# One decoder step with sparse attention: near page's turn, column groups for the last 64 tokens, and the place of the list products

## The chip, the cores and the metric

The kernel runs on one core of a Trainium2 chip. Its engines work side by side, each in the order of its own instruction stream, and meet at semaphores only: TensorE (PE, with its weight loads as PEld), VectorE (DVE), ScalarE (ACT), GpSimd (POOL) and SyncE (SP), which issues most DMAs. The metric is the device time of one execution in microseconds (us), as the median of three runs. A lower number is better.

## The reference, cut to what matters

```python
# DEPTH 1, D_MODEL 1024, 1024 prompt tokens + 8 sequences x 8 new tokens over a paged cache of 4096
q, k, v, qi, ki, wi, bg, cg, h = project(rmsnorm(x, g_mix), w_in)
s = relu(einsum('bthd,bsd->bths', qi, ki)); scores = einsum('bths,bth->bts', s, wi) * INDEX_SCALE
idx = top_k(where(k_pos <= q_pos, scores, -inf), 256)          # 256 keys for each query
a = softmax(q . k[idx] * HEAD_DIM ** -0.5 + rel_bias) . v[idx] # 8 heads of 64
b = bg * conv3(cg * h)                                         # gated short convolution, 512 channels
x = x + concat([a, b]) @ w_out
x = x + square(relu(rmsnorm(x, g_mlp) @ w_up)) @ w_down        # 1024 -> 4096 -> 1024
y = rmsnorm(x, g_final)
```

The prompt's keys, values and indexer keys and the new tokens' ones are outputs too.

## The kernel before, in words

There are 1088 tokens: 1024 of the prompt and 64 of the samples (8 sequences of 8). They are cut into nine tiles of tokens (`TILES`); the first eight hold 128 tokens, the ninth the 64 sample tokens. `NT` is 9.

The work runs in stages. First the norm and the indexer's projections and scores; then the **projections** of values, queries and keys and of the three parts of the convolution mixer; then the **attention** in 16 sub-steps for each of the eight sample sequences, with the prompt's attention woven in; then the output projection; then the MLP, which is more than half of the time. All of it is written out by hand for each engine, in the order in which the engine does it. No scheduler moves anything.

**Projections.** `UNITS` lists them: a unit is one output tile, and PE works through the list. The part that matters here reads k5, kt4, k6, kt5, k7, kt6, k8, kt7, kt8, cg(0,0), cg(0,1), cg(0,2), h(0,0), h(0,1), and so on. A unit `k` of tile x multiplies the normalized tokens of the tile (`nT`, as weights) with the key weights (`slab`, 512 columns): 8 matmuls in float32, each of which the trace shows as two records. ACT copies the result to `krow`, and `kt` x turns these rows with four transposes on PE. So kt x waits for ACT's copy of k x. Units take psum banks in turn, six of them, so each waits for the copy of the unit six places earlier. A unit `cg`, `h` or `bg` is 24 matmuls (8 slices of the contraction, each in three products of high and low parts); it needs the low parts that DVE makes of tokens and weights (`low_part`), and the first, cg(0,0), needs the low part of weight group 0.

**Lists.** Between the units PE does small products for the lists of physical rows that the sample sequences gather. `key_bits` (16 matmuls, L1633) needs the chosen keys' mask, which DVE makes at the end of a long bit search (L2304). `key_counts` (two matmuls, L1640 and L1641) needs what DVE makes of the bits (L2339, L2341), and sums it over keys. DVE then turns the counts into positions (L2347 and after) and makes eight one-hot matrices (`one_hot`, L2366 to L2370), one for each sequence; for each PE does a `key_list` (32 matmuls, L1647) at a place that `LIST_AFTER` sets: the first after cg(0,1), the second after h(0,0). DVE's stream there is: four low parts of tokens (L2331), the bits (L2339), three more low parts of tokens, the low part of weight group 0 (L2333), the wait for the counts and the positions (L2347), one_hot(0), the low parts of token tiles 7 and 8 and of weight group 1, one_hot(1). cg(0,2) needs the low part of token tile 8, h(0,0) that of weight group 1. one_hot(1) writes where key_list(0) reads, so it waits for it (`oh_done`).

**Bit search of the prompt.** In the same stretch ACT does passes over the scores (`sign_pass`, L1211) between its copies, two or fewer behind each unit; each needs a candidate that POOL makes from the counts of the pass before (L949 to L962). ACT also makes the high parts (L1221, L1222, L1230).

**Attention.** PE, ACT and DVE each loop over the sub-steps u, and 16 of them belong to a sample sequence b. For the sample sequence PE turns two gathered pages of keys (`k_turn`, L1694, into banks 4 and 5) at even places and makes the logits of two pages (`k_logits`, L1712 and L1719, bank 6) at odd ones; `vals` (L1792) multiplies probabilities and gathered values. ACT copies bank 4 (L1260) and bank 5 (L1262) in `kt_evac`. The page right before the new tokens, the *near page*, is turned apart: `near_turn` (L1704, bank 4) needs bank 4 empty, so ACT's copy L1260 of the k_turn just ahead of it; ACT copies it in `near_evac` (L1268). It is done in sub-step u = 16b - 1, for b = 1 to 7 (b = 0 is ahead of the loop), and the next k_turn into bank 4, in sub-step 16b, waits for its copy. For the prompt, a pair of heads takes four sub-steps: `logits` (L1811, L1817), on DVE the sum with the bias and the maximum (L2505), on ACT the exponential (`exp`, L1282), on DVE the division (`scale`, L2525), then on PE the turn of the probabilities (`turn`, L1833), their copies (L1276, L2533) and `values` (L1851).

## Time and profile before

| | us |
|---|---|
| median of 3 runs | 1767.03 (1766.81 to 1767.19) |
| the profiled execution | 1766.39 |
| its span | 1764.6 |
| PE busy | 1682.9 |
| PE weight loads busy | 1417.7 |
| DVE busy | 844.6 |
| ACT busy | 696.9 |
| POOL busy | 583.5 |

The page of the profile gives busy times, the chain of work that ended last, and the costliest groups by line. A view of the trace asks for one stretch, line or engine. PE, PEld, DVE, ACT, POOL and SP are the engines; a releaser behind an arrow is what ended an idle time, and "issue" means that nothing shown was waited for. The granted clock (PEclk) is a share of full speed: 1.00 is 2.4 GHz and 0.50 is 1.2 GHz. Times are counted from the start of the span.

### The profile page before, as it was taken

The numbers are of one execution on the slowest core, as the hardware profiler recorded it, in microseconds if no ns is written. First come the engines' busy times: TensorE is split into PE (matmuls) and PEld (weight loads), VectorE is DVE, ScalarE is ACT, GpSimd is POOL, SyncE is SP. The second block draws the span as 40 slices with busy tenths as digits, with TensorE's granted clock in tenths as the row PEclk, the third lists the DMA queues.
The fourth block names the chain that finished last, engine by engine and source line by source line (L and its number), as shares of the span: only waits on it lengthen the run. The fifth ranks groups of instructions, "written<-read, shape, count | busy, mean of one in ns | idle before, by whom it ended". The sixth has DMA issues, their size and how long they took to land.

```text
span 1764.6 us, 29699 instructions
## 1 busy us (share of the span) xinstructions
PE 1682.9 (95%) x11356; PEld 1417.7 (80%) x11356; DVE 844.6 (48%) x2043; ACT 696.9 (39%) x1464; POOL 583.5 (33%) x715
## 2 busy tenths in 40 slices
PE   8999999999979888889899999999999999999998
PEld 6653554799956555555589999999999999999997
DVE  5583889987634444555564433223232323232424
ACT  4575877687155444434352222212121212122123
POOL 1100335368535666555312504022222222130400
PEclk8999999999989989999999999999999999999999
DMA  8211321135877655555730101020201111111102
GB/s 249 47 48 52 109 65 39 53 121 177 254 232 255 198 180 183 176 178 164 244 97 1 48 28 70 1 95 0 78 17 48 48 48 48 48 48 48 60 1 101
DMA packets 88619, 174.34 MB, mean 99 GB/s; under 512 B 10619, under 2 KB 38639, under 8 KB 88258
## 3 DMA queue, kind: packets, MB, share of 16 engines
q1 hardware_dynamic: 67138, 101.17, 17.4%
q0 software_dynamic: 21376, 71.75, 13.5%
q8 instruction: 68, 1.11, 0.3%
q14 instruction: 37, 0.30, 0.1%
HBM read 152.01 MB, written 20.88 MB: 98 GB/s over the span
## 4 chain that ended last, share of the span: by engine, by line
PE 84%; issue 7%; DVE 5%; ACT 2%; another core or an unknown queue 1%; DMA 1%; DVEq 0%; SPq 0%; ACTq 0%
PE psum L2027 7%; PE psum L2025 7%; PE psum L2014 7%; PE psum L2013 7%; PE psum L2015 7%; PE psum L2026 7%; PE psum L1540 3%; PE psum L1694 3%; PE psum L1811 3%; PE psum L1541 3%; PE psum L1542 3%; PE psum L1833 2%; PE psum L1719 2%; PE psum L1851 2%; PE psum L1792 2%
## 5 line engine op out<-in xcount | busy, mean ns | idle before, releaser
L2013 PE MATMUL psum<-n_hi,wup_hi 128*128 128x384 f32 (+1 forms) x768 | 251.0, 327 | 0.0
L2025 PE MATMUL psum<-h_hi,wdn_hi 128*128 128x384 f32 (+1 forms) x768 | 250.9, 327 | 0.0
L2015 PE MATMUL psum<-n_hi,wup_lo 128*128 128x384 f32 (+1 forms) x768 | 250.8, 327 | 0.0
L2014 PE MATMUL psum<-n_lo,wup_hi 128*128 128x384 f32 (+1 forms) x768 | 250.8, 327 | 0.0
L2027 PE MATMUL psum<-h_hi,wdn_lo 128*128 128x384 f32 (+1 forms) x768 | 250.2, 326 | 0.0
L2026 PE MATMUL psum<-h_lo,wdn_hi 128*128 128x384 f32 (+1 forms) x768 | 250.1, 326 | 0.0
L1364 ACT ACTIVATE hrelu<-psum 128x384 f32<-128x384 f32 (+1 forms) x96 | 45.4, 473 | 503.8 <-PE psum L2015 503.8
L2675 DVE TENSOR_TENSOR h_lo<-h_full,h_hi 128x384 fp32r<-128x384 f32 (+1 forms) x96 | 112.6, 1186 | 260.8 <-ACT h_hi L1372 250.8
L2680 DVE TENSOR_TENSOR x_region<-psum,x_region 128x384 f32<-128x384 f32 (+1 forms) x192 | 102.9, 536 | 252.6 <-PE psum L2027 251.6
L1035 POOL TENSOR_TENSOR wup_lo<-wup_full,wup_hi 128x4096 fp32r<-128x4096 f32 x8 | 72.6, 9070 | 386.5 <-ACT wup_hi L1340 386.5
L1211 ACT ACTIVATE arena<-x_region,arena 128x384 bf16<-128x384 f32 (+2 forms) x192 | 166.5, 872 | 6.2 <-POOL arena L962 6.2
L995 POOL DMA_INDIRECT arena<-in_cache_v,arena x128 | 124.7, 974 | 114.0 <-PE psum L1792 74.0
L2014 PEld LDWEIGHTS psum<-n_lo,wup_hi 128*128 128x128 f32 x768 | 144.2, 188 | 0.1
L2013 PEld LDWEIGHTS psum<-n_hi,wup_hi 128*128 128x128 f32 x768 | 144.2, 188 | 0.1
L2015 PEld LDWEIGHTS psum<-n_hi,wup_lo 128*128 128x128 f32 x768 | 144.2, 188 | 0.0
L2025 PEld LDWEIGHTS psum<-h_hi,wdn_hi 128*128 128x128 f32 x768 | 144.2, 188 | 0.0
L2026 PEld LDWEIGHTS psum<-h_lo,wdn_hi 128*128 128x128 f32 x768 | 144.2, 188 | 0.0
L2027 PEld LDWEIGHTS psum<-h_hi,wdn_lo 128*128 128x128 f32 x768 | 144.1, 188 | 0.0
L995 POOL DMA_INDIRECT arena<-in_cache_k,arena x96 | 97.3, 1013 | 73.9 <-PE psum L1694 45.2
L1276 ACT ACTIVATE arena<-psum 128x512 f32<-128x512 f32 (+3 forms) x64 | 33.1, 517 | 181.2 <-PE psum L1833 121.6
L1517 PE MATMUL psum<-arena 128*128 128x512 f32 (+1 forms) x224 | 99.6, 601 | 0.0
L1540 PE MATMUL psum<-nh_hi,slab_r 128*128 128x384 f32 (+1 forms) x288 | 95.1, 330 | 0.0
(348 smaller groups left out, 3249.0 us busy)
## 6 DMA issues: line engine op xcount, KB each, us to landing
wup_full<-in_w_up SPq DMA_DIRECT2D x8, 2048.0 KB, 7.7
wdn_full<-in_w_down SPq DMA_DIRECT2D x8, 2048.0 KB, 7.7
arena<-k_scratch SPq DMA_DIRECT2D x32, 256.0 KB
arena<-in_x_prompt SPq DMA_DIRECT2D x14, 512.0 KB, 8.8
arena<-in_w_in SPq DMA_DIRECT2D x3, 2048.0 KB
arena<-in_w_in SPq DMA_DIRECT2D x12, 512.0 KB
k_scratch<-arena SPq DMA_DIRECT2D x24, 256.0 KB
out<-arena SPq DMA_DIRECT2D x17, 256.0 KB, 9.0
```

Source lines behind the costliest of these rows:

```text
L995: pool.indirect_dma_start(ring[:, r % 4, kk, :], None, src, bass.IndirectOffsetOnAxis(ap=slotidx[:, c:c + 1], axis=0)).then_inc(ring_in[r ...
L1211: act.activation(signs[:, sign_at[s]:sign_at[s] + SEGW[s]], seg[s], ACT.Sign, bias=cand[:, s:s + 1], scale=-1.0, accum_out=cnt[:, s:s + 1] ...
L1517: i = pe.matmul(b[0:w, :], nT[:, k, o:o + w], slab[:, 1, k, :], start=(k == 0), stop=(k == KT - 1))
L1540: pe.matmul(b[:, 0:w], w_hi(g)[:, k, :], n_hi_, start=(k == 0), stop=False)
L2013: pe.matmul(b, wu_hi[:, k, col], n_hi[:, k, o:o + w], start=(k == 0), stop=False)
L2014: pe.matmul(b, wu_hi[:, k, col], n_lo[:, k, o:o + w], start=False, stop=False)
L2015: i = pe.matmul(b, wu_lo[:, k, col], n_hi[:, k, o:o + w], start=False, stop=(k == KT - 1))
L2025: pe.matmul(b, wd_hi[:, f, col], h_hi[:, hf, 0:w], start=(f == 0), stop=False)
L2026: pe.matmul(b, wd_hi[:, f, col], h_lo[:, hf, 0:w], start=False, stop=False)
L2027: i = pe.matmul(b, wd_lo[:, f, col], h_hi[:, hf, 0:w], start=False, stop=(f == 3))
L2675: dve.tensor_tensor(h_lo[:, hf, 0:w], h_full[:, hf, 0:w], h_hi[:, hf, 0:w], ALU.subtract).then_inc(h_ready, 1)
L2680: dve.tensor_tensor(xT[:, j, o:o + w], group_bank(u, last)[:, 0:w], xT[:, j, o:o + w], ALU.add).then_inc(y_done, 1)
```

## The change

Three things change. (1) On PE `near_turn` goes from its place ahead of `k_logits` to the end of the sub-step, behind `k_logits` and `vals`; on ACT `near_evac` goes behind the exponential `exp(p, 1)` of the sub-step. (2) For the ninth tile (64 tokens) the value and the key unit no longer do 8 matmuls of 512 columns into 64 psum partitions; they do 16 of 256 columns, the left half of the columns into partitions 0 to 63 and the right half into 64 to 127 of the same bank. ACT copies each half apart. (3) `key_bits` goes from behind k6 to behind k7, and `key_counts` from behind k7 to behind cg(0,0).

```diff
@@ ACT, unit(u); the key unit alike, into krow @@
-                    ins = act.activation(V[0:TILES[x][1], x, :], b[0:TILES[x][1], :], ACT.Copy)
+                    if x == NT - 1:
+                        act.activation(V[0:64, x, 0:256], b[0:64, 0:256], ACT.Copy)
+                        ins = act.activation(V[0:64, x, 256:512], b[64:128, 0:256], ACT.Copy)
+                    else:
+                        ins = act.activation(V[:, x, :], b, ACT.Copy)
...
@@ ACT, sub-steps @@
+                if t == 3 and 0 <= p < NPR:
+                    exp(p, 1)
                 if b < DB and x == 1:
                     near_evac(b)
-                if t == 3 and 0 <= p < NPR:
-                    exp(p, 1)
...
@@ PE, unit(u), kinds v and k @@
-                    for k in range(KT):
-                        i = pe.matmul(b[0:w, :], nT[:, k, o:o + w], slab[:, 1, k, :], start=(k == 0), stop=(k == KT - 1))
+                    if w < P:
+                        for k in range(KT):
+                            for e in range(2):
+                                i = pe.matmul(b[64 * e:64 * e + 64, 0:256], nT[:, k, o:o + w], slab[:, 1, k, 256 * e:256 * e + 256],
+                                              start=(k == 0), stop=(k == KT - 1), skip_group_check=True)
...
@@ PE, behind the units @@
-                if (kind, x) == ("k", 6):
+                if (kind, x) == ("k", NT - 2):
                     key_bits()
-                if (kind, x) == ("k", NT - 2):
+                if (kind, x) == ("cg", (0, 0)):
                     key_counts()
...
@@ PE, sub-steps @@
                     k_turn(b, x // 2)
-                if b < DB and x == 1:
-                    near_turn(b)
                 if u in FOLD:
...
                         pe.wait_ge(lg_taken[e], CHUNKS_TO[NPR])
+                b, x = divmod(u + KLEAD, SEQU)
+                if b < DB and x == 1:
+                    near_turn(b)
```

On PE, from k6 on, before: L1517 are the units k6, k7 and k8, L1522 their transposes, L1633 is `key_bits`, L1640 and L1641 are `key_counts`, L1540 begins cg(0,0).

```order
186 L1517 MATMUL psum<-arena 128x512 x8
187 L1633 MATMUL psum<-x_region,arena 128x16 x16
188 L1522 MATMUL psum<-arena 128x128 x4
189 L1517 MATMUL psum<-arena 128x512 x8
190 L1640 MATMUL psum<-x_region 128x256
191 L1641 MATMUL psum<-x_region 128x256
192 L1522 MATMUL psum<-arena 128x128 x4
193 L1517 MATMUL psum<-arena 64x512 x8
194 L1522 MATMUL psum<-arena 128x128 x4
195 L1522 MATMUL psum<-arena 128x64 x4
196 L1540 MATMUL psum<-nh_hi_53,slab_r 128x384
```

The same stretch now (all lines stand 14 lower in the file: L1531 and L1527 are the key units, L1536 the transposes, L1647 is `key_bits`, L1554 to L1556 are cg(0,0)).

```order
186 L1531 MATMUL psum<-arena 128x512 x8
187 L1536 MATMUL psum<-arena 128x128 x4
188 L1531 MATMUL psum<-arena 128x512 x8
189 L1647 MATMUL psum<-x_region,arena 128x16 x16
190 L1536 MATMUL psum<-arena 128x128 x4
191 L1527 MATMUL psum<-arena 64x256 x16
192 L1536 MATMUL psum<-arena 128x128 x4
193 L1536 MATMUL psum<-arena 128x64 x4
194 L1554 MATMUL psum<-nh_hi_53,slab_r 128x384
...
217 L1556 MATMUL psum<-nh_hi_54,slab_r 128x384
218 L1654 MATMUL psum<-x_region 128x256
219 L1655 MATMUL psum<-x_region 128x256
```

The bits stand one key tile later; the counts now stand behind the 24 matmuls of cg(0,0) and ahead of cg(0,1).

On PE in the attention, sub-step u = 31, before: L1694 is the k_turn ahead, L1704 the near page's turn, L1712 and L1719 `k_logits`, L1792 `vals`, L1851 the next sub-step.

```order
1168 L1694 MATMUL psum<-arena 128x128 x8
1169 L1704 MATMUL psum<-arena 128x128 x4
1170 L1712 MATMUL psum<-x_region,arena 128x128
1171 L1719 MATMUL psum<-arena 32x128 x8
1172 L1792 MATMUL psum<-arena 32x256 x4
1173 L1851 MATMUL psum<-arena 64x128 x4
```

And now (L1708 the k_turn, L1726 and L1733 `k_logits`, L1806 `vals`, L1718 the near page's turn, L1865 the next sub-step).

```order
1168 L1708 MATMUL psum<-arena 128x128 x8
1169 L1726 MATMUL psum<-x_region,arena 128x128
1170 L1733 MATMUL psum<-arena 32x128 x8
1171 L1806 MATMUL psum<-arena 32x256 x4
1172 L1718 MATMUL psum<-arena 128x128 x4
1173 L1865 MATMUL psum<-arena 64x128 x4
```

Thirteen matmuls now stand between the last transpose of the k_turn and the near page's turn; in u = 15 there are nine, since no `vals` stands there yet. DVE's stream is the same in both kernels.

## Rows read from the trace of the kernel before

**Rows 1.** The page: PE's busy share, and the chain that ended last.
```profile
PE 1682.9 (95%) x11356; PEld 1417.7 (80%) x11356; DVE 844.6 (48%) x2043; ACT 696.9 (39%) x1464; POOL 583.5 (33%) x715
...
PE 84%; issue 7%; DVE 5%; ACT 2%; another core or an unknown queue 1%; DMA 1%; DVEq 0%; SPq 0%; ACTq 0%
```

**Rows 2.** Waits of PE over the whole span: us in total, times, longest.
```profile
PE psum L1704 <- ACT arena L1260: 7.5, 6, 1.7
PE psum L1851 <- issue: 6.6, 15, 1.0
```

**Rows 3.** PE in order of time, projections: start, length, records, [idle before].
```profile
308.45 0.55 PE L1633 MATMUL psum<-x_region,arena 128*128 128x16 bf16 x16 [2.57 <-DVE arena L2304]
...
309.32 8.73 PE L1517 MATMUL psum<-arena 128*128 128x512 f32 x16
...
318.63 7.08 PE L1517 MATMUL psum<-arena 128*64 128x512 f32 x16
...
326.85 0.44 PE L1540 MATMUL psum<-nh_hi,slab_r 128*128 128x384 f32 x1
...
335.40 0.98 PE L1647 MATMUL psum<-arena 128*128 128x48 bf16 x32
...
344.00 0.98 PE L1647 MATMUL psum<-arena 128*128 128x48 bf16 x32
```

**Rows 4.** DVE in order of time, the same stretch.
```profile
315.17 0.66 DVE L2339 TENSOR_SCALAR x_region<-psum,arena 128x256 f32<-128x256 f32 x1
...
319.69 1.21 DVE L2333 TENSOR_TENSOR slab_r<-arena,slab_r 128x1024 fp32r<-128x1024 f32 x1
320.83 0.98 DVE L2347 TENSOR_TENSOR_SCAN x_region<-arena,psum 128x32 f32<-128x32 f32 x8
...
332.01 1.96 DVE L2331 TENSOR_TENSOR nh_lo<-arena,nh_hi 128x512 fp32r<-128x512 f32 x4
333.89 1.22 DVE L2333 TENSOR_TENSOR slab_r<-arena,slab_r 128x1024 fp32r<-128x1024 f32 x1
336.42 5.31 DVE L2366 TENSOR_SCALAR arena<-x_region 128x128 bf16<-128x128 bf16 x32 [1.31 <-PE psum L1647]
...
343.83 1.22 DVE L2333 TENSOR_TENSOR slab_r<-arena,slab_r 128x1024 fp32r<-128x1024 f32 x1
```

**Rows 5.** PE in order of time, attention: matmuls in two groups of 64 columns.
```profile
656.99 0.66 PE L1851 MATMUL psum<-arena 128*64 128x128 f32 x8
```

**Rows 6.** ACT in order of time, the same stretch.
```profile
310.52 0.58 ACT L1143 ACTIVATE arena<-psum 128x512 f32<-128x512 f32 x1
```

**Rows 7.** Busy time by stretch; the third value from the end is PEclk.
```profile
309.20:313.10 3.90, 3.90 (x8) 1.65 (x7) 3.76 (x11) 3.90 (x10) 3.21 (x10) 0.56 0.18 69
```

**Rows 8.** PE in order of time around the near page's turns.
```profile
512.66 0.63 PE L1704 MATMUL psum<-arena 128*128 128x128 f32 x4 [0.45 <-ACT arena L1260]
...
541.09 0.63 PE L1704 MATMUL psum<-arena 128*128 128x128 f32 x4 [1.47 <-ACT arena L1260]
541.55 0.22 PE L1712 MATMUL psum<-x_region,arena 128*128 128x128 bf16 x1
...
542.71 0.66 PE L1851 MATMUL psum<-arena 128*64 128x128 f32 x8
...
579.69 1.09 PE L1704 MATMUL psum<-arena 128*128 128x128 f32 x4 [2.62 <-issue]
...
684.62 0.86 PE L1704 MATMUL psum<-arena 128*128 128x128 f32 x4
...
739.18 0.63 PE L1704 MATMUL psum<-arena 128*128 128x128 f32 x4 [1.14 <-ACT arena L1260]
```

**Rows 9.** ACT in order of time around one of them.
```profile
540.35 0.59 ACT L1260 ACTIVATE arena<-psum 128x512 f32<-128x512 f32 x1
...
541.75 0.60 ACT L1268 ACTIVATE arena<-psum 128x512 f32<-128x512 f32 x1 [0.32 <-issue]
542.25 0.50 ACT L1282 ACTIVATE arena<-arena 128x256 f32<-128x256 f32 x1
```

More of the change, by code:

```diff
@@ L1142, in unit @@
                         act.wait_ge(kst[x % 2], 16 * (x // 2))
-                    ins = act.activation(krow[0:w, x % 2, :], b[0:w, :], ACT.Copy)
+                    if x == NT - 1:
+                        act.activation(krow[0:64, x % 2, 0:256], b[0:64, 0:256], ACT.Copy)
+                        ins = act.activation(krow[0:64, x % 2, 256:512], b[64:128, 0:256], ACT.Copy)
+                    else:
+                        ins = act.activation(krow[0:w, x % 2, :], b[0:w, :], ACT.Copy)
                 elif kind == "kt":
@@ L1515, in unit @@
                     o, w = TILES[x]
-                    for k in range(KT):
-                        i = pe.matmul(b[0:w, :], nT[:, k, o:o + w], slab[:, 1, k, :], start=(k == 0), stop=(k == KT - 1))
+                    if w < P:
[3 more added lines that the diff above has]
+                                              start=(k == 0), stop=(k == KT - 1), skip_group_check=True)
+                    else:
+                        for k in range(KT):
+                            i = pe.matmul(b[0:w, :], nT[:, k, o:o + w], slab[:, 1, k, :], start=(k == 0), stop=(k == KT - 1))
                 elif kind == "kt":
```

## The prediction

> **What bounds the kernel now.** I read the page first: PE is busy for 95% of the span and holds 84% of the chain that ended last [rows 1]. So time is won or lost only where PE stands still, runs at its lower clock, or has fewer columns to stream. Then I read PE's waits. They are small and scattered, and three of them touch the change: the near page's turn (L1704) waits for ACT's copy, 7.5 us in six places [rows 2] (one of them, 1.66 us, is b = 0 ahead of the loop, which isn't moved), and once more it idles 2.62 us with nothing named; and the bits (L1633) wait 2.57 us for the mask [rows 3]. Then the timelines of PE, DVE and ACT between 299 and 345 us, where the list products move, and of PE around the eight L1704. The reader is to see there that DVE has no idle time from 308 us until its wait of 1.31 us at 336.42 [rows 4], while PE's second key list starts at 344.00, right when DVE has made its operand (the row at 343.83 is DVE's next work) [rows 3, 4]. Both engines bound this stretch together.
>
> **The last 64 tokens in two column groups.** Before, a unit of 8 matmuls is 16 records of 512 columns, 7.08 us less the 0.2 us tail: 6.9 us [rows 3]. The nearest row for the new form is L1851, also 128 rows by 64 columns in two groups: eight records of 128 columns in 0.66 us, each some 0.27 long, so a start each 0.056 us, while one such record by itself streams 0.107 us (128 of the 512 columns that took 0.43). Two groups run side by side. Then 32 records of 256 columns take 16 x 0.214 = 3.4 us: 3.4 us less on PE for v8 and 3.4 for k8. The other end is no gain at all. ACT's second copy costs it some 0.2 us (0.58 for 512 columns [rows 6]) off the path.
>
> The trace shows the second group at no cost [rows 5]. The Trainium skill ("TensorE: Matmul & The Clock Gate", "Packing small matmuls — row/col tiling") says that a weight load overlaps running matmuls only where the row group differs. The two groups here share their rows, so by that rule the loads would stand bare and little of the 3.4 us would come. In this trace the loads of L1851 do hide. What it would make of the time is the third rival.
>
> **The bits behind k7.** Before, the wait of 2.57 us at 308.45 is followed by a granted clock of 0.56 from 309.2 to 313.1 [rows 7]: k7's row is 8.73 us long, 1.65 more than k8's 7.08 [rows 3], which has as many columns. k6 ended at 305.9 (308.45 - 2.57). With v8 shorter PE gets there 3.4 us earlier: k6 ends at 302.5, kt5 takes 0.4, k7 runs at full clock until 309.7. The mask is there at 308.3, so the bits wait for nothing and end at 310.1; DVE wants them at 315.17 [rows 4], so that is free. But kt6 needs ACT's copy of k6, which stands behind passes that POOL's candidates set and stays at 310.52 to 311.1 [rows 6]: about 1 us of idle. k8 runs 311.6 to 315.1. kt8 needs ACT's copy of k8, which comes behind copies and high parts, at about 318.4. And cg(0,0) needs the low part of weight group 0, which DVE ends at 320.83 [rows 4]. So all three savings (3.4 + 3.4 + 2.6 + 1.65) stop against DVE: cg(0,0) starts at 320.9 and not at 326.85 [rows 3], 5.9 us earlier.
>
> **The counts behind cg(0,0).** DVE waits for the counts right behind that low part; before it went on at 320.83 without a pause. Now the counts come after cg(0,0), which takes 4.25 us (326.85 to 331.1), and take 0.4 us more: DVE goes on at 325.5, 4.7 us later. From there the chain is DVE's: its work from 320.83 to 332.01 is 11.2 us, then 1.9 us of low parts, 1.2 us for weight group 1, then one_hot(1), 7.4 us (336.42 to 343.83) [rows 4]. Only the wait of 1.31 us falls away (the key list it waited for is done by then), so the second list's operand is ready at 343.83 + 4.7 - 1.3 = 347.2: PE's L1647 starts 3.3 us later than at 344.00. PE idles some 7 us ahead of its first L1647 (cg(0,1) ends at 329.8, the operand is there at 336.7). Idle of 2.6 us was enough for the lower clock in the row; here PE stands still 4.7 of 5.1 us ahead of cg(0,0) and 7 us ahead of the list. Each time I expect up to 1.7 us, as in k7. In cg(0,0) it delays the counts, so all of it counts; ahead of cg(0,2) part falls on slack. Both at full price give 6.2, none gives 3.3. I take 1.1, below one full price, because the clock may fall and come back while PE is idle: 4.4 us later at the second list. Behind it PE had no wait until 478 us and DVE has slack, so the delay stays.
>
> **The near page's turn.** It waited for L1260, which ended at 540.94 for the turn at 541.09 [rows 8, 9]. Now `k_logits` and `vals` stand in the wait. They take 542.71 - 541.55 = 1.16 us at full clock; the gain of a place is the smaller of wait and work. b = 1: 0.45. b = 2, 4, 6, 7 (waits 1.47, 1.63, 1.14, 1.14; one row of each kind shown): 1.16 + 1.16 + 1.14 + 1.14. b = 3: wait 2.62, and the turn, `k_logits` and `vals` took 3 us at the lower clock, 1.4 more than the 1.62 us from 541.09 to 542.71; work in the wait is then about 2.1. b = 5: no wait, 0. Sum 7.2 us. ACT's exponential comes 0.9 us earlier (542.25 against the end of L1262 at 541.4), which DVE's division needs to keep up. ACT's copy of the near page now ends at about 542.6, and the next transposes into bank 4 come 1.7 us behind the turn, at 543.2: no new wait. The first copies to be late would be those of b = 1, where they come 1.0 us behind; 0.2 us at most. How much of 7.2 stays is the open term. The next idle times are often unnamed ones ("issue", 6.6 us at L1851 alone [rows 2]), and if they end at a fixed time the gain goes into them. The bounds are 0 and 7.2, and below nothing by 1 us if stalls fall worse. I take 5.0, since no PE wait follows within the next sub-step in the places read.
>
> **The sum.** +4.4 - 5.0 = -0.6 us. The profiled execution took 1766.39 us, 1.8 over its span and 0.6 under the median of 1767.03. Against the median: 1766.4 us. The output projection and the MLP are untouched and have no waits of this size.
>
> **Rivals.** *Faster:* the near turn keeps all 7.2 us, some half-clock stretches of the attention go with the waits (3 us as at 579.69 instead of 2.1), and the counts cost the bare 3.3: -3.9 to -5, about 1762.8. For it: PE runs without a gap behind most of the turns. Against it: the unnamed idle times on the chain, 7% of the span.
>
> *Slower:* the late counts decide. DVE's positions and one-hot matrices start only when PE has done cg(0,0); PE then waits at L1647 and drops to 1.2 GHz; 4.4 to 6.2 us, and of the near turn's gain no more than 1 or 2 us stays because the next unnamed idle time takes it. +3.5 to +5, about 1771.0. It decides as soon as the delay at the second L1647 exceeds what the seven turns keep by 3.5 us. For it: DVE's stretch without idle time [rows 4].
>
> *The column groups bring nothing:* then k8 ends near 321 and cg(0,0) starts near 322, the counts come 6 us late instead of 4.7, PE idles less ahead of it and keeps its clock: +4.6 at the second list, so 1766.6. That is the page's rule above, and it would hardly show in the time.
>
> *The change doesn't do what it says:* near turn's wait only moves, since L1260 is as late as before and the work behind it too short; that is 0.3 us a place for b = 2 and is in the sum.
>
> **How the numbers follow.** The forecast (within 3.5 us of no change) has 0.42, with the third rival's 0.05 in it; faster 0.34; slower 0.24. A measurement of this kernel tells about 0.2%, 3.5 us, from no change. The bounds of the sum are 3.3 - 10 (if lower-clock stretches go as well) and 6.2 + 1; the range with 8 in 10 is 1761.0 to 1772.0. The likeliest case by itself spans 1763.5 to 1770.5.
>
> **What would show it.** L1527 (after) with 32 records in 3.6 us. L1647 (`key_bits`) without a wait. cg(0,0) starting at about 321, held by DVE's weight part. DVE idle some 4.7 us ahead of its scan. PE idle some 7 us ahead of its first key list, and the second key list at 347 to 350. In the attention, L1718 waiting under 0.5 us in most of the seven places. I am wrong if the scan does not wait, or if PE's other idle time in the attention changes by more than 4 us.

## The result, and the profile after

| | before | after |
|---|---|---|
| median of 26 runs each, us | 1767.28 | 1772.76 |
| profiled execution, us | 1766.39 | 1773.55 |
| its span, us | 1764.6 | 1771.8 |
| start of the last product of the projections (L1675, after L1689), us | 477.4 | 484.1 |
| start of the last value product of the attention (L1851, after L1865), us | 878.8 | 885.5 |

The ratio after to before is 1.0029, 95% interval 1.0019 to 1.0039: the change makes the kernel about 5 us slower, and not, as forecast, 0.6 us faster. Single executions of either kernel lie up to 4 to 8 us from the median, so small differences below rest on many executions and their interval, or on the time of one fixed row.

Two rows divide the profiled executions into three pieces. The last product of the projections is one, the last value product of the attention the other. From the one to the other it is 401.4 us in both kernels, and behind it 885.8 and 886.3 us. Of the 7.2 us between the two profiles 6.7 are there at the end of the projections already. The row of the kernel before, from the view of line L1675 (median and extremes of one, then first and last start):

```profile
L1675 PE MATMUL psum<-arena x4: 272/272/273, 477.4 to 477.7; 128*18 128x128 f32 x4
```

The same for the kernel after:

```profile
L1689 PE MATMUL psum<-arena x4: 272/272/273, 484.1 to 484.4; 128*18 128x128 f32 x4
```

The page of the kernel after answers [rows 1]:

```profile
PE 1681.1 (95%) x11388; PEld 1425.0 (80%) x11388; DVE 844.4 (48%) x2043; ACT 697.4 (39%) x1466; POOL 581.2 (33%) x715
...
PE 89%; DVE 3%; issue 2%; ACT 2%; another core or an unknown queue 2%; DMA 1%; SPq 0%; POOL 0%; DVEq 0%; ACTq 0%
```

PE has 32 more records and is busy 1.8 us less, in a span that is 7.2 us longer. So work did go away, and idle time came; slower work hides in the busy time. The page can't tell where; PE in order of time does, beside [rows 3]. In the kernel after, L1527 is the projection in column groups, L1647 the bits, L1536 the transposes of a key tile, L1554 cg, L1654 and L1655 the counts, and L1661 the key lists:

```profile
190.24 3.67 PE L1527 MATMUL psum<-arena 128*64 128x256 f32 x32
...
303.15 7.03 PE L1531 MATMUL psum<-arena 128*128 128x512 f32 x16
310.02 0.55 PE L1647 MATMUL psum<-x_region,arena 128*128 128x16 bf16 x16
...
310.99 3.67 PE L1527 MATMUL psum<-arena 128*64 128x256 f32 x32
...
315.63 0.43 PE L1536 MATMUL psum<-arena 64*128 64x64 f32 x4 [0.38 <-ACT arena L1149]
...
321.57 0.66 PE L1554 MATMUL psum<-nh_hi,slab_r 128*128 128x384 f32 x1 [5.51 <-issue]
...
328.26 0.28 PE L1654 MATMUL psum<-x_region 128*128 128x256 bf16 x1
...
340.05 1.46 PE L1661 MATMUL psum<-arena 128*128 128x48 bf16 x32 [7.20 <-DVE arena L2385]
...
350.68 0.97 PE L1661 MATMUL psum<-arena 128*128 128x48 bf16 x32
```

Up to 316 us every saving is there. Then PE stands still for 5.51 us ahead of cg(0,0) and for 7.20 us ahead of the first list, and the second list starts at 350.68 instead of 344.00. From there to the end of the projections nothing is made good: 6.7 us at either place. DVE in the same stretch, beside [rows 4]:

```profile
320.25 1.22 DVE L2348 TENSOR_TENSOR slab_r<-arena,slab_r 128x1024 fp32r<-128x1024 f32 x1
328.69 1.00 DVE L2362 TENSOR_TENSOR_SCAN x_region<-arena,psum 128x32 f32<-128x32 f32 x8 [7.22 <-PE psum L1655]
...
339.91 1.96 DVE L2346 TENSOR_TENSOR nh_lo<-arena,nh_hi 128x512 fp32r<-128x512 f32 x4
341.79 1.22 DVE L2348 TENSOR_TENSOR slab_r<-arena,slab_r 128x1024 fp32r<-128x1024 f32 x1
342.92 5.30 DVE L2381 TENSOR_SCALAR arena<-x_region 128x128 bf16<-128x128 bf16 x32
```

DVE waits 7.22 us for the counts, where it waited for nothing before. Its first one-hot matrices are done at 339.91 instead of 332.01, and 10.4 us of its own work later (3.0 us of low parts, then the matrices of the second list) PE gets the second list. Busy time by stretch of the kernel after (sum of stretch, then PE, PEld, DVE, ACT, POOL; the third value from the end is the granted clock, the next the DMA share):

```profile
317.00:321.00 4.00, 0.00 (x0) 0.00 (x0) 4.00 (x7) 0.94 (x1) 0.00 (x0) 0.89 1.05 280
321.00:325.00 4.00, 3.43 (x11) 3.46 (x12) 0.47 (x1) 0.00 (x0) 0.00 (x0) 0.50 0.52 130
325.00:329.00 4.00, 4.00 (x20) 3.83 (x19) 0.31 (x3) 0.54 (x2) 0.00 (x0) 0.76 0.00 0
337.00:341.00 4.00, 0.95 (x24) 0.95 (x25) 3.96 (x11) 0.00 (x0) 0.48 (x2) 0.52 0.00 0
341.00:345.00 4.00, 3.50 (x27) 3.39 (x25) 4.00 (x17) 0.00 (x0) 0.00 (x0) 0.63 0.01 4
```

The clock is at its lower level behind both idle times. cg(0,0), from 321.57 to the counts at 328.26, takes 6.7 us; before it took 4.25.

The attention ought to have given back 5 us, and didn't. Waits of PE between 515 and 900 us in the kernel after (us in total, times, longest; L1718 is the near page's turn, L1847 and L1708 other turns, L1865 the values, L1806 and L1733 the work put into the turn's wait):

```profile
PE psum L1847 <- issue: 9.1, 8, 2.3
PE psum L1847 <- ACT arena L1284: 8.3, 8, 2.7
PE psum L1865 <- issue: 5.4, 14, 1.0
...
PE psum L1708 <- issue: 2.9, 6, 0.7
PE psum L1733 <- issue: 2.7, 3, 1.0
PE psum L1718 <- ACT arena L1268: 2.3, 2, 2.0
...
PE psum L1718 <- issue: 0.6, 1, 0.6
```

And of the kernel before in the same stretch:

```profile
PE psum L1833 <- ACT arena L1276: 9.0, 8, 2.7
PE psum L1851 <- issue: 6.6, 15, 1.0
PE psum L1704 <- ACT arena L1260: 5.4, 4, 1.6
...
PE psum L1833 <- issue: 4.6, 7, 1.4
...
PE psum L1704 <- issue: 2.6, 1, 2.6
PE psum L1694 <- issue: 1.3, 2, 0.9
```

The turn's own waits fell from 5.4 + 2.6 = 8.0 us to 2.3 + 0.6 = 2.9. Summed over all rows of the view, unnamed idle time at other lines rose from 23.7 to 28.6 us, at L1847 (L1833 before) alone from 4.6 to 9.1. PE's idle time in this stretch, summed over the rows of the view, is 44.6 us before and 44.2 after. (The stretch leaves out the turn of b = 1 before and holds it after; over all seven places the turn's waits are 8.5 us before and 3.1 after, of which 1.96 are at b = 4.)

### The profile page after: what moved, and what is told of

It is laid out like the page before. It is cut to its first block, busy times and chain, and to the rows that moved or that the text cites. A ratio compares the mean times of both kernels' runs of the same rounds, so it can differ in the third digit from the quotient of the medians.

```text
span 1771.8 us, 29765 instructions
## 1 busy us (share of the span) xinstructions
PE 1681.1 (95%) x11388; PEld 1425.0 (80%) x11388; DVE 844.4 (48%) x2043; ACT 697.4 (39%) x1466; POOL 581.2 (33%) x715
## 4 chain that ended last, share of the span: by engine, by line
PE 89%; DVE 3%; issue 2%; ACT 2%; another core or an unknown queue 2%; DMA 1%; SPq 0%; POOL 0%; DVEq 0%; ACTq 0%
PE psum L2042 7%; PE psum L2040 7%; PE psum L2029 7%; PE psum L2028 7%; PE psum L2030 7%; PE psum L2041 7%; PE psum L1531 5%; PE psum L1544 3%; PE psum L1708 3%; PE psum L1554 3%; PE psum L1555 3%; PE psum L1556 3%; PE psum L1825 3%; PE psum L1847 2%; PE psum L1733 2%
## 5 line engine op out<-in xcount | busy, mean ns | idle before, releaser
L1554 PE MATMUL psum<-nh_hi,slab_r 128*128 128x384 f32 (+1 forms) x288 | 96.7, 336 | 6.0 <-issue 5.5
L1555 PE MATMUL psum<-nh_lo,slab_r 128*128 128x384 f32 (+1 forms) x288 | 95.4, 331 | 0.0
```

Source lines behind the costliest of these rows:

```text
L1554: pe.matmul(b[:, 0:w], w_hi(g)[:, k, :], n_hi_, start=(k == 0), stop=False)
L1555: pe.matmul(b[:, 0:w], w_hi(g)[:, k, :], n_lo_, start=False, stop=False)
```

## The experiments

My theory behind the result: the counts' place costs some 6 us through DVE, the near turn's gain goes into later idle time, and the column groups bring and cost nothing. The rivals: the column groups harm through idle time and the lower clock, or the near turn's move harms. All runs were made in five rounds (12 executions each, 6 of e6 and e13). The runs came to different chips, on which the kernel before takes 1769 us (e1 to e4) or 1780 us (the others), so the ratio to the kernel before on the same chip is what compares. "End" is the start of the last product of the projections, 477.4 in the kernel before, read from one profile. Four kernels have the same projections (before, e1, e8, e15) and end at 477.4, 477.4, 475.6 and 478.1, so a difference of less than some 2.5 us between two ends decides nothing by itself.

| run | ratio to before (95%) | end, us |
|---|---|---|
| the change | 1.0029 (1.0019 to 1.0039) | 484.1 |
| e1 near turn alone | 0.9986 (0.9968 to 1.0004) | 477.4 |
| e2 column groups alone | 1.0009 (0.9995 to 1.0024) | 476.7 |
| e3 list products alone | 1.0026 (1.0009 to 1.0044) | 484.7 |
| e4 change, counts ahead of cg(0,0) | 0.9994 (0.9981 to 1.0008) | 476.3 |
| e5 change, PE filled ahead of the first list | 1.0020 (1.0005 to 1.0036) | 484.6 |
| e6 change, lists one unit later | 1.0068 (1.0051 to 1.0085) | 489.4 |
| e7 near turn, bits, counts behind k8, lists later | 1.0016 (1.0002 to 1.0030) | 482.4 |
| e8 near turn on PE alone | 1.0000 (0.9982 to 1.0018) | 475.6 |
| e9 change, PE filled ahead of cg(0,0) | 1.0035 (1.0021 to 1.0049) | 481.7 |
| e10 change without near turn | 1.0038 (1.0025 to 1.0051) | 484.8 |
| e11 e6 with DVE's low parts early | 1.0025 (1.0010 to 1.0040) | 483.2 |
| e12 e4 with low parts early, lists later | 1.0005 (0.9989 to 1.0022) | 476.4 |
| e13 the change again | 1.0046 (1.0029 to 1.0063) | 484.0 |
| e14 e4 without near turn | 0.9996 (0.9985 to 1.0007) | 476.1 |
| e15 near turn alone, again | 1.0001 (0.9984 to 1.0018) | 478.1 |
| e16 near turn, bits, counts behind k8 | 0.9999 (0.9986 to 1.0012) | 477.9 |

**The parts apart.** e1 has the change's edits of the near turn alone, e2 those of the column groups (v8, k8 and ACT's two copies), and e3 this:

```diff
-                if (kind, x) == ("k", 6):
+                if (kind, x) == ("k", NT - 2):
                     key_bits()
-                if (kind, x) == ("k", NT - 2):
+                if (kind, x) == ("cg", (0, 0)):
                     key_counts()
```

> Only the near page's turn (and ACT's exponential ahead of its copy) moves; projections and lists as before. Theory (late counts cost it all, the near turn's gain leaks into later unnamed idle times): between -2 and 0 us against before, second key list at 344.0 as before, the waits of the near turn for ACT's copy fall from 7.5 to under 3 us, but the idle time called issue of L1851 and its neighbours rises by as much. Rival 1 (the prediction's term): -5.0 us. Rival 2 (the move of the near turn is what costs): +3 us or more, with waits behind the near turn that were not there.

> Only v8 and k8 in two column groups; bits behind k6, counts behind k7, near turn as before. Theory (the 7 us saved stop against the mask and DVE's weight part): 0 us against before, within 1.5; the bits wait about 6 us for the mask instead of 2.57, k8 takes 3.7 us, the second key list is at 343 to 344. Rival (column groups harm by themselves, because more idle time lowers the clock): +3 us or more, with granted clock under 0.7 behind the longer wait in k7 and again in cg(0,0), and the second list late by that.

> Only the bits behind k7 and the counts behind cg(0,0); v8 and k8 as before, near turn as before. Theory (DVE waits for counts that PE makes after cg(0,0)): +4 us against before (3.5 to 6): the scan waits some 5.5 us, the second list comes at about 348. PE has hardly any idle time ahead of cg(0,0) here, so cg(0,0) runs at full clock and the delay is some 2 us smaller than in the whole change, where the second list came at 350.7. Rival (the delay comes from PE's idle time and lower clock that the column groups bring, not from the counts' place): within 1.5 us of before.

The list products alone do all of it: end 484.7, +0.26%. The column groups alone leave the end within 0.7 us, and e14, which has them, stands at 0.9996, so the rival that they harm falls; in e2 the bits wait 6.00 us for the mask, as forecast from the 3.4 us saved. PE's rows of e3 around the counts:

```profile
328.22 0.28 PE L1640 MATMUL psum<-x_region 128*128 128x256 bf16 x1
...
340.04 1.46 PE L1647 MATMUL psum<-arena 128*128 128x48 bf16 x32 [7.25 <-DVE arena L2370]
...
351.30 0.98 PE L1647 MATMUL psum<-arena 128*128 128x48 bf16 x32
```

The counts come at 328.22 here and at 328.26 in the whole change. In e3 k8 is long and PE stands still little, so cg(0,0) starts late, at 323.89, and runs at full clock (1.00 from 325 to 329). In the whole change it starts at 321.57 and runs at the lower clock for most of its length. The column groups' saving ahead of cg(0,0) is thus undone twice, by the idle time that waits for DVE and by the clock behind it. My expectation that e3 would be 2 us better than the whole change was wrong for this reason, and because its second list is late by the clock as well (351.30, with 0.50 from 337 to 345): more on that with e16.

**The counts' place.** e4 is the whole change, but:

```diff
-                if (kind, x) == ("cg", (0, 0)):
+                if (kind, x) == ("kt", NT - 1):
                     key_counts()
```

> The whole change, but the counts come right behind the transposes of the last key tile, ahead of cg(0,0), where PE is idle anyway; the bits stay behind k7. Theory (the counts' place is the cause): DVE's scan no longer waits, the second key list is at 344 or a little earlier, and the time is 5 to 7 us under that of the whole change, that is about that of before (-2 to +1 us). Rival (column groups and idle time at the lower clock are the cause, or the near turn): still 3 us or more above before.

PE's rows of e4:

```profile
316.47 0.28 PE L1654 MATMUL psum<-x_region 128*128 128x256 bf16 x1 [0.67 <-DVE x_region L2356]
...
332.42 0.98 PE L1661 MATMUL psum<-arena 128*128 128x48 bf16 x32
342.83 0.98 PE L1661 MATMUL psum<-arena 128*128 128x48 bf16 x32 [0.53 <-DVE arena L2385]
```

The counts are made in PE's idle time, DVE's scan waits for nothing, and the end is 476.3 instead of 484.1, though PE stands idle ahead of cg(0,0) and is at the lower clock in it (0.50 from 321 to 325) just as in the whole change. Moving these two products accounts for the loss.

From the second list on nothing is lost or won any more: in all fourteen profiles whose lists stand in their old places the end comes 133.3 to 133.5 us behind the start of the second list. So what follows looks at the second list.

**What sizes the delay.** e9 gives PE work in the idle time ahead of cg(0,0), so that the clock stays up; e5 does the same ahead of the first list. Neither changes what DVE waits for.

```diff
# e9, in cg(0,0), into its own bank
+                        if c == 0 and g == 0:
+                            for _ in range(96):
+                                pe.matmul(b[:, 0:P], cmpc[:, M_ONE:M_ONE + P], cmpc[:, M_ID:M_ID + P], start=True, stop=True, skip_group_check=True)
                         if c == 0:
                             pe.wait_ge(low_made, SPLIT_NO["w", g])
# e5, behind cg(0,1)
+                if (kind, x) == ("cg", (0, 1)):
+                    for _ in range(104):
+                        pe.matmul(bank(7)[:, 384:512], cmpc[:, M_ONE:M_ONE + P], cmpc[:, M_ID:M_ID + P], start=True, stop=True, skip_group_check=True)
```

> The whole change, with 96 extra products of 128 columns (some 5.1 us) inside cg(0,0), ahead of its wait for DVE's weight part, into its own bank, which its first product then overwrites: they fill the idle time of 5.5 us behind the last key tile. Theory (DVE's wait for the counts was forecast at 4.7 us and measured 7.22 because cg(0,0) ran at half clock, 6.8 us for 4.25): cg(0,0) runs at a granted clock over 0.9, the counts come at about 325.8 instead of 328.26, the scan waits 4.7 to 5 us, the end of the projections comes about 2.5 us earlier than in the whole change (481.6 instead of 484.1), and the time stands 3 us above before instead of 5. Rival (the lateness has another cause, the transfers that share the stretch, or the fill only delays cg(0,0)): counts at 328 as before the fill.

> The whole change, with 104 extra products of 128 columns behind cg(0,1), ahead of the first key list, into columns of bank 7 that nobody reads: some 5.7 us of work in PE's idle time of 7.2 us. Theory (of the 6.7 us at the second key list, 4.65 us are the later operand, 340.05 against 335.40, and 2.0 us the lower clock behind the idle time): the first list stays at about 340.0, the granted clock from 337 to 345 is over 0.9 instead of 0.52 and 0.63, the second list comes about 2 us earlier, at 348.7, and the time is 1.5 to 2.5 us under that of the whole change. Rival (the second list is held by DVE's operand, so the clock costs nothing): second list stays at 350 to 351, with a wait for DVE, and the time with it.

PE in e9:

```profile
315.35 5.53 PE L1549 MATMUL psum<-x_region 128*128 128x128 bf16 x96
320.93 0.44 PE L1557 MATMUL psum<-nh_hi,slab_r 128*128 128x384 f32 x1
...
325.22 0.28 PE L1657 MATMUL psum<-x_region 128*128 128x256 bf16 x1
```

DVE in e9:

```profile
325.65 1.00 DVE L2365 TENSOR_TENSOR_SCAN x_region<-arena,psum 128x32 f32<-128x32 f32 x8 [4.77 <-PE psum L1658]
```

With PE kept busy cg(0,0) runs at 1.00 and takes 4.3 us, DVE waits 4.77 us instead of 7.22, and the end is 481.7, 2.4 us earlier, as expected. The lower clock in cg(0,0) is worth 2.4 us of DVE's wait. That the end shows the same 2.4 is in part luck: DVE started 0.6 us earlier in this profile, the first list is 3.05 us earlier (337.00), and behind it 0.7 us are lost again (second list at 348.34). Of the 2.4 us the time shows nothing (+0.35%, where +0.15% was due beside the +0.29% of the change); the interval, 2.5 us to each side, does not decide that, since the change itself came out at +0.46% when it was measured again (e13).

In e5 the fill fails as a remedy, and the rival was right. PE in e5:

```profile
340.85 0.97 PE L1661 MATMUL psum<-arena 128*128 128x48 bf16 x32 [1.43 <-DVE arena L2388]
...
351.27 0.98 PE L1661 MATMUL psum<-arena 128*128 128x48 bf16 x32 [0.53 <-DVE arena L2388]
```

The clock is 1.00 from 337 to 349, and the second list is still 10.4 us behind the first and waits for DVE. The clock behind the first idle time costs in full, since DVE waits for what PE makes there. Behind the second it is free in the profile of the change but for 0.2 us, since DVE needs 10.4 us to its next operand and PE at full clock would wait for it. That slack is only 0.5 us, the wait at the second list in e4 and e5, beyond the 1 us that cg(0,2) waits; where the lower clock lasts longer, it costs too. In e13, the same kernel as the change, it is 0.50 from 337 to 345, and the second list starts 1.4 us after DVE's last matrix is done (0.1 before, 0.3 in the change).

**Can PE's work be put into the idle time?** e6 is the change with each list one unit later. e7 does so without the column groups, with the counts behind k8:

```diff
-LIST_AFTER = {("cg", (0, 1)): 0, ("h", (0, 0)): 1, ("bg", (0, 0)): 2, ("cg", (1, 0)): 3,
-              ("h", (1, 0)): 4, ("h", (1, 2)): 5, ("bg", (1, 2)): 6, ("h", (2, 0)): 7}
+LIST_AFTER = {("cg", (0, 2)): 0, ("h", (0, 1)): 1, ("bg", (0, 1)): 2, ("cg", (1, 1)): 3,
+              ("h", (1, 1)): 4, ("bg", (1, 0)): 5, ("cg", (2, 0)): 6, ("h", (2, 1)): 7}
```

> The whole change, with each of the eight key lists one projection unit later (the first behind cg(0,2), the second behind h(0,1), and so on). Theory (late counts cost time only because PE stands idle ahead of the first list, while units that need nothing of it stand behind): one unit of about 4 us goes into the idle time of 7.2 us, the clock falls less, and the end of the projections comes 4 to 6 us earlier than in the whole change, at 478.5 to 480 instead of 484.1; the time is that of before within 2 us. Rival (DVE's chain through the lists sets the end of the projections, whatever PE does in between): the end of the projections stays at 483 to 485 and new waits of PE for DVE turn up between 345 and 480.

> The near page's turn as in the change; v8 and k8 as before; the bits behind k7, the counts behind k8 (ahead of the last two key tiles' transposes), and each key list one projection unit later. Theory: k7 runs at full clock without the wait of 2.57 us ahead of the bits, cg(0,0) starts at about 321.6 instead of 326.85, DVE gets its counts at 320.9 instead of waiting, and the unit that stands in front of the first list keeps the 5 us; the end of the projections is 4 to 5 us earlier than before and the time 5 to 8 us under before, the fastest of all. Rival (a wait for DVE or for a bank takes the 5 us back, because DVE's evacuations follow its lists): the end of the projections as before, time -1 to -3 us, which is the near turn alone.

Both failed, and neither as the rival had it. PE's row of e6 that shows why (in e7 the same wait is 3.83 us):

```profile
341.68 0.61 PE L1554 MATMUL psum<-nh_hi,slab_r 128*128 128x320 f32 x1 [9.17 <-DVE nh_lo L2346]
```

cg(0,2) needs the low part of token tile 8, and DVE makes that behind the first one-hot matrices (the row of the kernel after at 339.91). So the unit that I put in front of the first list waits 9.17 us, the list behind it, and DVE's second matrices behind the list (5.74 us). e11 and e12 move that low part (tiles 7 and 8) ahead of the scan, e11 in the change, e12 in e4:

```diff
-            for kind, x in SPLITS[4:8]:
+            for kind, x in SPLITS[4:10]:
                 low_part(kind, x)
...
-            for kind, x in SPLITS[8:NT + 2]:
+            for kind, x in SPLITS[10:NT + 2]:
                 low_part(kind, x)
```

> The whole change with two more moves: DVE makes the low parts of token tiles 7 and 8 (1.9 us) ahead of its wait for the counts, in the 7.2 us in which it stands still, and every key list comes one unit later, as in the run where that alone cost 12 us. Theory (that run failed because cg(0,2) in front of the first list needs the low part of token tile 8, which DVE made behind the first list's operand): PE's wait of 9.17 us at cg(0,2) is gone, the first list is at 340 with one more unit behind it, the second at 348.5 to 350 behind h(0,1), the end of the projections at 478 to 481 instead of 484.1 and 489.4, and the time within 2 us of before. Rival (DVE's chain holds the later lists as well): end of the projections at 484 or later.

> Column groups, near turn, bits behind k7, counts behind the last key tile's transposes, DVE's low parts of token tiles 7 and 8 ahead of its scan, each key list one unit later. Theory: the first list's operand comes 1.9 us later than with the counts there alone (about 337 instead of 332.4 on PE, behind cg(0,2)), the second at about 346 behind h(0,1), where before one unit less was done at 344.0: 1.5 to 2 us ahead of before at the end of the projections (475.5), and with the near turn 3 to 4.5 us under before, the fastest. Rival (the idle time ahead of the first list and its lower clock take it back, or later lists wait): end of the projections at 477 or later, -2.5 us at most.

The wait at cg(0,2) is gone in both, and e11 ends 6.2 us earlier than e6. But e11's second list comes at 350.52, no earlier than in the change, and DVE's later matrices wait for PE, so the end is 483.2, outside my 478 to 481. e12 ends where e4 does, at 476.4 and not at the expected 475.5. With the units in front, PE fills the hole, and the list that DVE waits for is then late by that unit. e16 leaves out column groups and shift:

```diff
# before, with the near turn of the change
-                if (kind, x) == ("k", 6):
+                if (kind, x) == ("k", NT - 2):
                     key_bits()
-                if (kind, x) == ("k", NT - 2):
+                if (kind, x) == ("k", NT - 1):
                     key_counts()
```

> Near turn, bits behind k7, counts behind k8, lists behind the same units as before, no column groups. Theory (DVE's chain sets the second list, so PE's 5 us ahead of cg(0,0) bring only DVE's wait of 1.31 us at the first list): end of the projections 0.5 to 1.3 us earlier than before, at 476 to 477, no idle time ahead of cg(0,0) and full clock in it; time 0 to -3 us against before. Rival (PE's earlier start of cg(0,0) stays): 472 to 473 and -5 us or more.

cg(0,0) starts there at full clock at 322.70, 4.2 us earlier than before, and the first list at 333.28 after a wait of 1.87 us for DVE; the second is at 344.55. The end, 477.9, is not earlier than before and lies outside my 476 to 477. PE's two lists in e16, and DVE's next work behind the matrices of the second:

```profile
333.28 0.98 PE L1647 MATMUL psum<-arena 128*128 128x48 bf16 x32 [1.87 <-DVE arena L2371]
...
344.55 0.98 PE L1647 MATMUL psum<-arena 128*128 128x48 bf16 x32
```

```profile
343.55 1.22 DVE L2334 TENSOR_TENSOR slab_r<-arena,slab_r 128x1024 fp32r<-128x1024 f32 x1
```

DVE's chain of 10.4 us per list is a floor under the second list, and here it would allow 343.6. PE came 1 us later, without a wait on the way but for 0.99 us at cg(0,2): the granted clock is 0.82 from 333 to 337 and 0.75 from 337 to 341. So DVE's chain takes most of PE's lead, and the lower clock behind PE's wait takes the rest. The same is so in e3, e9 and e13, where the second list starts 0.9 to 1.4 us after its operand is there and PE does not wait at it.

**The near turn.** e8 has PE's edit alone (ACT's order as before), e15 repeats e1, e10 is the change without the near turn, e13 the change again beside it, and e14 is e4 without the near turn.

> Of the change only PE's part of the near turn: the turn goes to the end of its sub-step, ACT's copy of the near page stays ahead of its exponential. Theory (PE's wait is what gave the 2.5 us, ACT's order is a matter of avoiding a new wait): -1 to -3 us against before, as with both parts, but ACT now waits for the turn before its exponential, so DVE's division comes up to 1 us later. Rival (ACT's order matters as much): 0 to +3 us against before, with more idle time of PE for ACT behind the near turns.

> The whole change without the near page's turn: column groups and both list products moved, the turn and ACT's exponential where they were. Theory (the parts add up: lists +5 to +7, column groups about 0, the near turn -2.5): 0.35 to 0.45% above before (+6 to +8 us), about 2.5 us above the whole change; the end of the projections at 484 as in the whole change. Rival (the near turn brought nothing that stays): +5 us, as the whole change.

> The whole change once more, beside its parts on one chip. Both theories: end of the projections 6 to 7 us later than before, +0.2 to +0.4% (+4 to +6.5 us). It is the reference for the three runs beside it.

> Column groups, bits behind k7, counts behind the last key tile's transposes; the near page's turn as before. Theory A (the near turn's gain goes into unnamed idle times further on, as 5.1 us less wait at its own rows and 4.9 us more unnamed idle time elsewhere show between 515 and 900 us): end of the projections at about 476.3 to 476.8, and the time within 1 us of before, no more than 1.5 us above the same kernel with the near turn. Theory B (the near turn keeps 2.5 us or more): 2.5 us or more above the same kernel with it, that is +1 to +2 us against before.

> The near turn alone once more, on another chip perhaps, since its interval from -0.32 to +0.04% did not tell 0 from -5 us. Theory A: -2 to 0 us against before. Theory B: -2.5 to -5 us.

e13 came out at +0.46%, above the expected 0.2 to 0.4%; its interval overlaps that of the first measurement. The three kernels with only the near turn stand at -0.14, 0.00 and +0.01%, each to 0.18% on either side: -0.04% in the mean, some 0.8 us, with about 2 us to each side. The pairs agree: with and without it -0.06 and -0.04% (e4, e14), +0.29 or +0.46 and +0.38% (the change, e13, e10). So the term of 5.0 us is excluded, and nothing shows that more than 1 or 2 us stays. Whether ACT's order matters (e8 against e1 and e15) these intervals don't tell. Yet the turn's waits are gone in each profile: between 515 and 900 us PE idles 10.0 us at the turn in e14 and 3.1 in e15. The row of e14's waits of PE there (its L1718 is the turn, where it was):

```profile
PE psum L1718 <- ACT arena L1268: 10.0, 6, 3.2
```

Where the time went is only partly seen. In the first pair of profiles it is unnamed idle time at the next turns and logits (L1847, L1708, L1825 and L1831), while that at the values fell. In e14 and e15 the idle time of PE as a whole does fall, from 57.9 to 53.2 us, and the attention (from the last product of the projections to the last value product) is no shorter, 415.4 and 416.4 us. There the time went into slower work: between 515 and 900 us PE is busy for 326.3 us in e14 and 330.6 in e15, with no more records, at a granted clock of 0.96 and 0.92. That the turn's new place lowers the clock is not shown: in e13, which has it too, the clock is 0.95, and it is 0.94 in both kernels of the first pair. On this one chip the attention takes 406.8, 416.4 and 415.3 us in profiles with the turn moved (e13, e15, e16) and 415.4 without (e14), so one pair does not settle it. What the unnamed idle times wait for stays open, and so does why the saving does not stay.

## Why the prediction was wrong

**Column groups: right.** 32 records in 3.67 us, forecast 3.4 to 3.6, and 3.22 us of weight loads side by side with them; worth 0 in the time as far as its interval tells (e2, -0.05 to +0.24%), since all stops against DVE. The third rival's condition was not met.

**The bits behind k7: right.** No wait, k7 at full clock, bits at 310.02 (forecast 309.7), cg(0,0) at 321.57 (forecast 320.9). Two waits for ACT were forecast wrongly: 1 us of idle time ahead of kt6, where there is none, since the copy of k6 came at 304.37 and not at 310.52, and kt8 at 318.4, which came at 315.63. Neither changes anything, since cg(0,0) waits for DVE. What the lower clock in k7 costs is not fixed, though. In e8 the bits wait as long as before, and k7 behind them runs at full clock (its granted clock from 309 to 313 is 1.00):

```profile
308.14 0.55 PE L1633 MATMUL psum<-x_region,arena 128*128 128x16 bf16 x16 [2.56 <-DVE arena L2305]
...
309.02 7.03 PE L1517 MATMUL psum<-arena 128*128 128x512 f32 x16
```

With it the end of e8 is 475.6, against 477.4, 477.4 and 478.1 in the other three profiles of these projections.

**The counts behind cg(0,0): the right mechanism, a third too small.** I had DVE waiting 4.7 us, a second list 4.4 us late, and the delay staying to the end. It waits 7.22, the list is 6.7 us late, and the delay stays. The term that failed is the clock: I took 1.1 us for both idle times together, from "up to 1.7" each. cg(0,0) loses 2.4 us (6.7 for 4.25, and e9 gives that back, with a wait of 4.77 us), and the clock behind the first list 0.2. In the repeat, e13, it is 1.7 (5.94 for 4.25) and 1.3. Together that is 2.6 and 3.0 us, for 1.1. The k7 row [rows 3, 7], from which I priced it, is one case and not a bound: its 1.7 us more come from a shorter stretch at the lower clock than cg(0,0) has, whose products start 0.32 us apart from 321.57 until 326.83 and 0.17 to 0.18 behind. The rest of the delay is the profile's own start of DVE's work, some 0.6 us later at the same instruction (3.4 + 2.4 + 0.2 + 0.6 = 6.6). "Both at full price give 6.2" is 3.3 and two prices of 1.7 less 0.5 for slack, which the prediction doesn't work out; e4 and e5 show that slack, 0.53 us.

**The near page's turn: the step that failed.** I had 7.2 us saved at the turn's places and 5.0 of them kept. The waits there fell by 5.4 us in the seven places (5.1 in the stretch above); only b = 4 failed, with 1.96 us where 0.5 were forecast. So the forecast of the place was right in the main, and the step from there to the sum was wrong. "No PE wait follows within the next sub-step in the places read" looked one sub-step ahead. In the change unnamed idle time rose by 4.9 us at other lines between 515 and 900 us, above all at the turns, and that is the sign that the prediction named itself ("changes by more than 4 us"). In e15 beside e14 it did not rise (32.0 and 33.4 us), and PE's work took longer at a lower granted clock instead. 0.8 us stays of 5.0, give or take 2; that it does not stay is shown by the times, why it does not is open. I had written the bound of 0 and the reason for it, unnamed idle times on the chain [rows 1, 2], and put them in a rival with a chance of 0.24.

**The sum.** The counts at 6.7 instead of 4.4 and the turn at 0.8 instead of 5.0 turn -0.6 into +5.9 us, and +5.1 us were measured (0.29%, 3.4 to 6.9 us by its interval). The rival that says "late counts decide" gave 1771.0 and named both: the full delay at the second list, and a near turn that keeps no more than 1 or 2 us. The sum's own upper bound (6.2 + 1) was 7.2 us, that is 1774.2, and holds the result; I cut the range at 1772.0.

**A version that beats both** wasn't found. e4, e14 and e16 beat the change (0.9994, 0.9996 and 0.9999 against 1.0029), but none is told apart from the kernel before.

## What to carry to other kernels

Where two engines hand work back and forth, price a moved instruction on the chain of the engine that waits for it: here some 11 us of PE's savings (3.4 + 3.4 + 2.6 + 1.65) were worth nothing, and 7.2 us of DVE's wait cost 6.7. Where both engines are within 1 us of each other, as here at the second list, read both chains: the one that was behind may lead after the change. A wait that is filled with other work is a gain only if the next wait does not end at the same time as before; where unnamed idle times stand all along the stretch, take the local saving at near nothing until a run shows more. Idle time ahead of a product can cost a second time, by the lower clock behind it: in full if somebody waits for that product, and only beyond the slack if the engine waits again anyway. One row doesn't price it, since the same wait cost 1.7 us in one profile and nothing in another.

## What the runs showed of the hardware that was not expected

The same kernel takes 1769 us on the chip of e1 to e4 and 1780 us on those of the others, and in the profiles the difference is all in the attention: from the last product of the projections to the last value product it is 397 to 405 us on the first (e1 to e4) and 407 to 422 on the others, while the piece behind it takes 885 to 886 us everywhere. e1 and e15 are one kernel on two chips: 397.2 and 416.4 us in the attention, 477.4 and 478.1 ahead of it, 886.1 and 885.8 behind it. The attention is where transfers fill much of the time (a DMA share of 0.66 between 515 and 900 us in the kernel before), so a gain there is better measured on more than one chip. Why the chips differ is not shown.

After 5.5 us without work cg(0,0) ran at 1.2 GHz for most of its length (0.50 from 321 to 325, 0.76 from 325 to 329). In e9, with the same transfers (a DMA share of 1.09 from 317 to 321, 1.05 in the change) but with PE busy ahead of it, it kept 2.4 GHz. So here the clock followed PE's own work and not the transfers. But a wait of one length does not always bring the lower clock: 2.56 to 2.60 us ahead of the bits brought it in the kernel before, e1 and e15, and not in e8.
